# Weights stored block by block, and token tiles loaded and turned ahead of the modulation work

## The diff under test

1. The host lays out each weight matrix in column blocks of 256 or 512, inside a block by partition (row modulo 128) and then by the 8 row groups. A partition's part of a block is then one contiguous stretch (8 KB for 256 columns, 16 KB for 512), where before it was 8 stretches of 1 KB or 2 KB. The DMAs keep their order, buffers and waits.
2. On prompts cores the first modulation block's DMA, and so all of that queue behind it, waits for the fifth token tile (`ld_x4`).
3. On prompts cores `FRONT` has all `X` ahead of all `M`, and `X2` ahead of `S4`.

```diff
-    d_wmod = din("w_mod", [2, D, 3 * D])
-    d_evin = din("ev_w_in", [D, 4096])
-    d_evout = din("ev_w_out", [D, D])
-    d_odin = din("od_w_in", [D, 2560])
-    d_odout = din("od_w_out", [D, D])
+    d_wmod = din("w_mod_first", [4, 128, 8, 512])
+    d_wlate = din("w_mod_late", [16, 128, 8, 256])
+    d_evin = din("ev_w_in", [16, 128, 8, 256])
+    d_evout = din("ev_w_out", [2, 128, 8, 512])
+    d_odin = din("od_w_in", [10, 128, 8, 256])
+    d_odout = din("od_w_out", [2, 128, 8, 512])
...
-                FRONT = [("S", 0), ("S", 1), ("S", 2), ("X", 0), ("M", 0), ("S", 4), ("X", 2), ("X", 4), ("M", 1), ("X", 6),
-                         ("S", 3), ("M", 2), ("M", 3), ("H", 0)]
+                FRONT = [("S", 0), ("S", 1), ("S", 2), ("X", 0), ("X", 2), ("S", 4), ("X", 4), ("X", 6), ("S", 3), ("M", 0),
+                         ("M", 1), ("M", 2), ("M", 3), ("H", 0)]
...
-                def fill(w2d, c0):
+                def fill(blocks, blk):
...
-                    gp.dma_start(out=w_of[W_BUFFER[n]][:], in_=w2d[:, c0:c0 + 256].rearrange("(kk p) c -> p kk c", p=128)
-                                 ).then_inc(*done(f"wb{W_BUFFER[n]}", n, 16))
+                    gp.dma_start(out=w_of[W_BUFFER[n]][:], in_=blocks[blk]).then_inc(*done(f"wb{W_BUFFER[n]}", n, 16))
...
                 def first_fill(f):
+                    if role == "prompts" and f == 0:
+                        pool.wait_ge("ld_x4", "P")
                     if role == "latents" and f >= 2:
                         pool.wait_ge("mod_pe", (0, 2 * (f - 2)))
-                    gp.dma_start(out=first_w[f], in_=d_wmod[0][:, f * 512:f * 512 + 512].rearrange(
-                        "(kk p) c -> p kk c", p=128)).then_inc(*done(f"mb{f}", "all", 16))
+                    gp.dma_start(out=first_w[f], in_=d_wmod[f]).then_inc(*done(f"mb{f}", "all", 16))
...
-                    gp.dma_start(out=w, in_=(d_evout if l == 0 else d_odout)[:, c0:c0 + n].rearrange(
-                        "(kk p) c -> p kk c", p=128)).then_inc(*done(f"wo{j}", (g, l), 16))
+                    gp.dma_start(out=w, in_=(d_evout if l == 0 else d_odout)[
+                        c0 // 512][:, :, c0 % 512:c0 % 512 + n]).then_inc(*done(f"wo{j}", (g, l), 16))
...
+    blocks = lambda w, n: np.ascontiguousarray(w.reshape(8, 128, -1, n).transpose(2, 1, 0, 3))
```

More of the change, by code:

```diff
@@ L1334, in mod_fill @@
                         pool.wait_ge("filt_pe" if j == 0 else "filt_dve", ("tap", 1, 0 if j == 0 else 7))
-                    l, b = LATE_MOD[j]
-                    gp.dma_start(out=modw[j % nmw], in_=d_wmod[l][:, b * 256:b * 256 + 256].rearrange(
-                        "(kk p) c -> p kk c", p=128)).then_inc(*done(f"mw{j % nmw}", j, 16))
+                    gp.dma_start(out=modw[j % nmw], in_=d_wlate[j]).then_inc(*done(f"mw{j % nmw}", j, 16))
                 def first_fill(f):
+                    if role == "prompts" and f == 0:
+                        pool.wait_ge("ld_x4", "P")
                     if role == "latents" and f >= 2:
                         pool.wait_ge("mod_pe", (0, 2 * (f - 2)))
-                    gp.dma_start(out=first_w[f], in_=d_wmod[0][:, f * 512:f * 512 + 512].rearrange(
-                        "(kk p) c -> p kk c", p=128)).then_inc(*done(f"mb{f}", "all", 16))
+                    gp.dma_start(out=first_w[f], in_=d_wmod[f]).then_inc(*done(f"mb{f}", "all", 16))
                 def out_fill(g, l, j):
                     c0, n, w = out_w(g, l)[j]
-                    gp.dma_start(out=w, in_=(d_evout if l == 0 else d_odout)[:, c0:c0 + n].rearrange(
-                        "(kk p) c -> p kk c", p=128)).then_inc(*done(f"wo{j}", (g, l), 16))
+                    gp.dma_start(out=w, in_=(d_evout if l == 0 else d_odout)[
+                        c0 // 512][:, :, c0 % 512:c0 % 512 + n]).then_inc(*done(f"wo{j}", (g, l), 16))
                 def scaled_tiles(g, l):
@@ L1395, in gpsimd_program @@
                                     ends(pool, ("P", 0, "att"), ("P", 0, "wout"))
-                                fill(d_evin, blk * 256)
+                                fill(d_evin, blk)
                                 if g == "S" and blk % 2 == 1:
@@ L1408, in gpsimd_program @@
                                     mod_fill(j)
-                        base = 2048 if l == 0 else 0
+                        base = 8 if l == 0 else 0
                         for blk in range(8 if l == 0 else 10):
@@ L1436, in gpsimd_program @@
                                 col = (0, 1, 2, 6, 3, 4, 7, 5)[blk] if l == 0 else blk
-                            fill(d_evin if l == 0 else d_odin, base + col * 256)
+                            fill(d_evin if l == 0 else d_odin, base + col)
                         if g == "S" or l == 0:
@@ L2848, in make_in_maps @@
     consts = _core_consts()
+    blocks = lambda w, n: np.ascontiguousarray(w.reshape(8, 128, -1, n).transpose(2, 1, 0, 3))
     shared = {
-        "w_mod": I["w_mod"], "ev_w_in": I["ev_w_in"][0], "ev_w_out": I["ev_w_out"][0],
-        "od_w_in": I["od_w_in"][0], "od_w_out": I["od_w_out"][0],
+        "w_mod_first": blocks(I["w_mod"][0][:, 0:2048], 512),
+        "w_mod_late": np.concatenate([blocks(I["w_mod"][0][:, 2048:], 256), blocks(I["w_mod"][1], 256)]),
+        "ev_w_in": blocks(I["ev_w_in"][0], 256), "ev_w_out": blocks(I["ev_w_out"][0], 512),
+        "od_w_in": blocks(I["od_w_in"][0], 256), "od_w_out": blocks(I["od_w_out"][0], 512),
         "hy_w1": I["hy_w1"][0], "hy_w2": I["hy_w2"][0], "hy_w3": I["hy_w3"][0],
```

## The program it belongs to

```python
shift, scale, gate = split(silu(cond) @ w_mod[l] + b_mod[l])   # w_mod[l]: 1024 x 3072
h = rms_norm(x, g) * (1 + scale) + shift
# l = 0
hy_u, hy_g, q, k, v, df_g = split(h @ ev_w_in)                 # 1024 x 4096
y_a = hyena(hy_u, filters) * silu(hy_g)                        # two long convolutions, by FFT
y_b = rms_norm(diff_attention(q, k, v)) * silu(df_g)
x = x + gate * (concat(y_a, y_b) @ ev_w_out)                   # 1024 x 1024
# l = 1
q, k, v, g = split(h @ od_w_in)                                # 1024 x 2560
x = x + gate * ((gqa_attention(q, k, v) * silu(g)) @ od_w_out)
# after both: a last rms_norm
```

## Where the time went without the edit

| | |
|---|---|
| Time, median of 3 | 813.67 us (812.76 to 816.83) |
| Profiled execution, own time | 807.66 us |
| its span, slowest core (7) | 806.3 us |
| spans, prompts cores / latents cores | 805.8 to 806.3 / 745.3 to 752.3 us |
| PE, DVE, ACT, POOL busy | 86%, 60%, 55%, 17% |
| Chain that ended last | PE 55%, DVE 16%, ACT 12%, DMA 8%, issue 7% |
| GpSimd's queue (q0) | 82240 packets, 45.88 MB, 45.2% of the 16 DMA engines' span |
| SyncE's queue (q1) | 20044 packets, 31.10 MB, 11.4% |
| Mean busy share of the DMA engines, 0 to 118 us | above 0.9 |

### Its profile

The page is one execution under the profiler, slowest core; times in us unless marked ns, Lnnn a source line. Parts: engine busy times, 40 slices in busy tenths (PEclk is TensorE's granted clock), DMA queues, the critical chain, the costliest instruction groups (busy, mean ns, idle before and its releaser), DMA issues.

```text
span 806.3 us, 14618 instructions; the slowest of 8 cores (745.3 to 806.3 us)
## 1 busy us (share of the span) xinstructions
PE 689.6 (86%) x4852; PEld 399.4 (50%) x4852; DVE 482.6 (60%) x926; ACT 440.6 (55%) x932; POOL 138.4 (17%) x108
## 2 busy tenths in 40 slices
PE   2379998998859898999997879889897999898993
PEld 0244444566636654444575656535644554463551
DVE  4845767764358857749842378744543673561584
ACT  2625586522267664554532568469545548854552
POOL 3000101211044410101110234202005511010000
PEclk9999999999988999999998979999999999999998
DMA  8997974799581008926977450049644006485022
GB/s 190 237 148 141 195 97 54 90 130 149 125 117 22 2 6 100 125 32 80 121 122 137 112 85 2 1 56 168 146 80 53 1 2 82 78 188 179 1 106 107
DMA packets 102363, 77.98 MB, mean 97 GB/s; under 512 B 3753, under 2 KB 97611, under 8 KB 102284
## 3 DMA queue, kind: packets, MB, share of 16 engines
q0 software_dynamic: 82240, 45.88, 45.2%
q1 hardware_dynamic: 20044, 31.10, 11.4%
HBM read 101.87 MB, written 20.97 MB: 152 GB/s over the span
## 4 chain that ended last, share of the span: by engine, by line
PE 55%; DVE 16%; ACT 12%; DMA 8%; issue 7%; DVEq 0%; SPq 0%; ACTq 0%; POOLq 0%
PE pball L1234 12%; PE pball L877 11%; PE pball L1009 10%; PE pball L1100 7%; DVE sb_region L2274 4%; PE pball L1190 3%; ACT sb_region L1831 3%; DMA ndk<-sb_ring 2%; PE pball L709 2%; ACT sb_region L1834 2%; DVE sb_region L2277 2%; PE pball L1132 2%; DMA sb_wbuf<-ev_w_in 2%; DMA sb_wbuf<-od_w_in 2%; ACT sb_region L1868 2%
## 5 line engine op out<-in xcount | busy, mean ns | idle before, releaser
L1912 ACT ACTIVATE sb_region<-pball 128x1024 bf16<-128x1024 f32 x64 | 63.3, 1016 | 35.4 <-PE pball L1132 35.4
L1009 PE MATMUL pball<-sb_region,sb_wbuf 128*128 128x512 bf16 x320 | 75.3, 385 | 5.3 <-DMA sb_wbuf<-ev_w_in 4.9
L1009 PE MATMUL pball<-sb_hT,sb_wbuf 128*128 128x512 bf16 x320 | 74.5, 382 | 4.4 <-DMA sb_wbuf<-ev_w_in 2.9
L1902 ACT COPY sb_ring<-pball 128x256 f32<-128x256 f32 x80 | 29.7, 373 | 56.0 <-PE pball L1100 20.1
L2187 DVE SCALAR_TENSOR_TENSOR sb_region<-sb_region,sb_vA 128x1024 f32<-128x1024 f32 x24 | 30.8, 1284 | 36.5 <-ACT sb_region L1762 36.5
L1009 PEld LDWEIGHTS pball<-sb_region,sb_wbuf 128*128 128x128 bf16 x320 | 30.7, 99 | 40.5 <-issue 7.6
L1234 PE MATMUL pball<-sb_wide,sb_ybuf 128*128 128x256 bf16 (+1 forms) x256 | 49.4, 340 | 1.2 <-DVE sb_ybuf L2595 0.9
L1009 PEld LDWEIGHTS pball<-sb_hT,sb_wbuf 128*128 128x128 bf16 x320 | 30.5, 98 | 39.2 <-issue 5.9
L1190 PE MATMUL pball<-sb_region 128*128 128x130 bf16 x512 | 38.6, 233 | 11.1 <-DVE sb_ring L2564 10.6
L2274 DVE TENSOR_TENSOR sb_region<-sb_region,sb_spec 128x1024 bf16<-128x1024 bf16 x64 | 40.0, 686 | 12.3 <-ACT sb_region L1811 10.2
L1706 ACT ACTIVATE sb_ring<-sb_x 128x1024 bf16<-128x1024 f32 (+1 forms) x32 | 33.2, 1036 | 23.8 <-DVE sb_x L2634 18.7
(11 more groups left out here) (214 smaller groups left out, 1512.7 us busy)
## 6 DMA issues: line engine op xcount, KB each, us to landing
sb_wbuf<-ev_w_in POOLq DMA_DIRECT2D x20, 512.0 KB, 9.6
sb_x<-xp SPq DMA_DIRECT2D x16, 512.0 KB, 8.8
y_p<-sb_x SPq DMA_DIRECT2D x16, 512.0 KB, 3.8
sb_wbuf<-od_w_in POOLq DMA_DIRECT2D x14, 512.0 KB, 7.0
sb_ring<-ev_w_in POOLq DMA_DIRECT2D x12, 512.0 KB, 8.5
sb_x<-w_mod POOLq DMA_DIRECT2D x4, 1024.0 KB, 33.7
sb_modw<-w_mod POOLq DMA_DIRECT2D x8, 512.0 KB, 6.9
sb_ring<-w_mod POOLq DMA_DIRECT2D x8, 512.0 KB, 6.6
```

Of the source, the lines that this page charges most:

```text
L1009: mm = te.matmul(pb[b], wb[:, kc, c2 * 128:(c2 + 1) * 128], HT(*a.tag)[:, kc, tb * 512:(tb + 1) * 512], start=(kc == 0), stop=(kc == 7))
L1912: ac.activation(E[i % 8], pball[:, b * 512:(b + 2) * 512], AF.Exp, scale=a.scale).then_inc(*done("att_act", (a.tag, "E", i)))
```

## Timing with the edit

Run time went down by 1.1%.

The changed kernel took 804.66 us (median; 803.03 to 806.18), a ratio of 0.9892 to the kernel before with a 95% interval of 0.9865 to 0.9919: 1.1% faster, 8.8 us by the ratio, where 803 us was forecast. The program has a slower state, with a lower clock on some cores, in some of its executions, and all ratios here compare executions outside it, so that they need not be the quotient of two medians.

A forecast was written before the change was run, and what follows sets the result against it. The slowest core, on prompts, was taken as bound by its opening (engine order and weight landing together), then weight landings and key stores on a chain mostly TensorE; 3 + 6 + 2 = 11 us gave 803 us, range 795 to 812.

The forecast's parts named there:

- DMA time per byte: Weight DMAs: a 4 KB packet takes 413 ns where eight small ones took 534, 23% less for input weights.
- Input blocks later on: End of the chain, landings of 8.14 and 7.89 us: 20 to 23% less time, 2 us gained at each.
- Stores of keys: Stores that hold up the ring before 196 us: a less full DMA shortens them, 2 us gained.
- Output weights: Later chain, the landing of 10.44 us: 20 to 23% less time, 2 us gained.
- Opening: Up to the first input product: turns done sooner and first input weights landing near 53 us, 3 us gained.
- The other side, 818 us: Opening: long packets no faster per byte, late modulation weights put first input product at 60 us; 818 us, slower 0.07.
- a price of 4 us: Opening: the wait for the fifth token tile gives back some 4 of 6.7 us saved by faster weight DMAs.

## Afterwards

### Why the prediction was right in its sum and wrong in some of its terms

The main cause of the gain is that weight blocks stored as one stretch per partition land sooner in the two key and value stages of layer 0 (one for each group of tokens, from its first key product to its first scores), where TensorE waits for an input block. With only the eight blocks of those stages laid out anew the kernel took 804.95 us, a ratio of 0.9936, where the whole change gave 0.9892. In the traces of all six kernels with these blocks in the new layout the two stages together are 5.4 to 6.4 us shorter than in the kernel before, and 0.3 us in the one kernel that changed the opening and left the layout. The other 4 thousandths of the whole change (1 to 8 by the two intervals) were not traced to a stage. What keeps the layout from being a loss is the wait that holds the first modulation weights back until the fifth token tile has landed: the layout alone took 820.79 us, a ratio of 1.0121, and with that wait added 807.45 us, 0.9952.

- **DMA time per byte.** The prediction drew a line through packets of about 500 and 1107 bytes and worked out 23% less time for a block. Measured in 300 to 400 us it was 28% less (94.8 us of engine time per MB instead of 132.6). Right, a little small.
- **Input blocks later on: 4 us forecast.** TensorE's wait for them in 180 to 460 us fell from 7.4 to 8.5 us to 2.8 to 4.8 us, by 3.0 to 5.0 us on each prompts core, and the fills that stayed on the chain are 1.1 to 2.1 us shorter each. Right.
- **Stores of keys: 2 us forecast, by a less full DMA.** The runs do not bear this out. ScalarE's waits for stores of keys and values in 170 to 460 us fell from 15.2 to 15.7 us to 12.5 to 13.8 us on cores 1, 3 and 5, and rose from 14.9 to 18.4 on core 7, which also gained least (3.8 us of span against 5.0 to 9.8). With only the eight blocks of these stages in the new layout, the waits for stores of keys rose to 15.7 to 18.9 us on three of four cores, and the two stages became 6.4 us shorter all the same. In the changed kernel they became 6.3 us shorter, of which the fills' waits make 3.0 to 5.0. Where the other 1 to 3 us came from stays open.
- **Output weights: 2 us forecast.** On the slowest core the transfer fell from 10.44 to 10.05 us, and from the first scores of the first group to the first key product of the second the kernel gained 1.1 us, all other work of that stretch in it. This term was too large, by a factor of about two if it had all of the 1.1 us and of five by the transfer.
- **Opening: 3 us forecast, 0.2 measured.** This step failed. It had the last turn end at 42.6 us, the spectrum at 46.6, the modulation products at 50 and the first input product at 52, held to 53 by the weights.
- **The other side, 818 us, by modulation weights that start late and come last.** With the new order and the wait on the old layout the first input product came at 55.95 us, 0.5 us late, and the ratio was 1.0001. That danger was not there: with the tokens ahead of them and not beside them, four blocks of the old layout landed 19.4 us (median) after their issue instead of 33.7, and the first input weights behind them at 55.5 to 55.7 us, where it had been 54.7 to 55.6.
- **What the prediction did not see.** It took the wait as a price of 4 us. It is the part that saves the change. Queues share an engine packet for packet: in 20 to 36 us, 954 token packets against 962 weight packets before, and 347 against 347 with the layout alone. With weight packets of 598 ns instead of 117 ns a packet of each queue took 2.7 times as long, the token queue moved 0.63 MB instead of 3.06 (its packets in that stretch were also smaller), the first square sum began 20 us late and the first input product 21 us late. Shown from the other side: with all weights in the new layout but the first 4 MB, and neither the wait nor the new order, the first square sum began near 19.5 us and the kernel took 805.43 us, 0.9914, which can't be told from the whole change.
- **The new order of turns and modulation products** is worth some 6 thousandths on top of layout and wait (0.9952 to 0.9892), 3 to 9 by their intervals. 3.5 us of it are in the opening (first input product at 58.7 us without it, 55.2 with it). Of these, 1.0 to 2.4 us are the first modulation product's wait for its late weights, which held the list; the rest was not taken apart. So order and wait belong together: the order mends what the wait costs.

The sum came out near, 803 forecast and 804.66 measured, 11 us of gain forecast and 8.8 measured, because the key and value stages gave the 6 us that the prediction had in two terms for them, where the opening gave next to nothing and the output weights at most half. That it came out so near is in part luck: the traces hold 6.8 of the 8.8 us, and one of the two terms that make the 6 was not borne out.

### What to carry to other kernels

Store a weight block as one stretch per partition when its fills end waits; look for those waits by stage first, as here two stages held nearly all of the gain that the traces show. Then ask what else shares the DMA at that moment. Longer packets in one queue slowed the other queue on the same engines, and what counts is the time of one packet of each together: it rose from 276 to 738 ns, and the other queue got 2.7 times fewer packets through. So what must land first has to be issued alone, or the bulk behind it held back or sent in short packets, as the run with the first 4 MB in the old layout shows. A wait added for that reason can be worth more than it costs, and it has to be judged together with the order of the work that consumes the held transfer.

### What the runs showed of the hardware

- Two queues with work waiting got the same number of packets through, whatever their length: 954 to 962, 347 to 347 and 956 to 960 packets in 16 us. With packets of 598 ns instead of 117 ns in one of them, the other's packets fell to 36%, and its bytes to a fifth, since they were also smaller.
- TensorE's lower clock can pass unseen in the column of granted clock: it read 1.00 in 46 to 50 us of the changed kernel while products of 512 columns took 623 ns each and started 0.43 us apart; at the full clock they took 379 to 382 ns, 0.22 us apart.
- A gap of TensorE filled with products brought the clock up on all four cores, at no cost that could be measured, but it held on only three of them for the work behind it (to 48.2 to 51.5 us, and to 42.6 on the fourth). It fell there during the modulation products of two columns and the stop in them, and the first input products were 0.43 us apart.
- The same opening, in the same program order, ran its spectrum at either clock: at the full one from about 49 us on on all four cores of the kernel before, and at the lower one to its end on three of four cores of the kernel that differs from it only in eight later weight blocks. The first input product came at 55.2 us on the fourth and at 57.1 to 57.2 on the three.
